# A weight tile of its own for modulation, two more down-weight tiles, and shift modulation issued inside the projection

### What is the reference?

```python
for i in range(DEPTH):                       # DEPTH = 2, D_MODEL = 1024, D_FF = 2816
    sh_m, sc_m, gt_m, sh_f, sc_f, gt_f = split(silu(cond) @ ada_w[i] + ada_b[i], 6)
    h = rmsnorm(x, g[0]) * (1 + sc_m) + sh_m
    m = fourier_mix(h) if i % 2 == 0 else attention(h)
    x = x + gt_m * rmsnorm(m, g[1])
    f = rmsnorm(x, g[2]) * (1 + sc_f) + sh_f
    x = x + gt_f * rmsnorm((silu(f @ w_gate[i]) * (f @ w_up[i])) @ w_down[i], g[3])
```

### What does the change do?

The modulation units of the first layer's last gate group, and the first four of layer 1, load into a tile of their own (`wh`) and no longer into the `w8` ring; the first four are spread over 6 calls each, where it was 5, and the pause behind them is shorter. The shift units (0, 1, 0..3) run on TensorE within the first projection, after output block 6 of token block 1, and no longer after the statistics of the norm behind it. The down weights of "s.0" alternate between the two `wd` tiles and two new ones (`wde`) in the upper halves of the memory where the prompt's hidden state lies; their first load waits for the prompt's residual update.

```diff
@@ the rings of tiles
         wm = ring("wm", [sb("wm%d" % i, o, (2, 8, 128)) for i, o in enumerate(wm_at)])
+        wh = ring("wh", [sb("wh0", O_WD + 6400, (2, 8, 128))])
+        wde = ring("wde", [sb("wde%d" % i, o + 8192, (NFC, 128)) for i, o in enumerate((O_A, O_B))])
         wd = ring("wd", [sb("wd_%d" % i, O_WD + 5632 * i, (NFC, 128)) for i in range(2)])
@@
         def mod_ring(unit):
 
+            if unit[:2] == (0, 1) and unit[2] >= 8 or unit in MODS1[:4]:
+                return wh, "wh"
             return (wm, "wm") if unit[0] == 0 and not (unit[1] == 1 and unit[2] >= 8) else (w8, "w8")
@@
         def down_ring(stg_, dc):
-            return (wdx, "wdx") if stg_ == "s.1" and dc >= 2 else (wd, "wd")
+            return (wdx, "wdx") if stg_ == "s.1" and dc >= 2 else (wde, "wde") if stg_ == "s.0" and dc % 4 >= 2 else (wd, "wd")
@@ TensorE
-            def project_first(gates):
+            def project_first(gates, shifts):
@@
-                        if blk == 1 and oc == 0:
-                            for _ in gates:
+                        if blk == 1 and oc in (0, 6):
+                            for _ in (shifts if oc else gates):
                                 pass
                 post_stat("p.f", 7, 1)
 
-            def norm_first(shifts, scales):
+            def norm_first(scales):
                 for c in range(8):
                     pre_stat("p.0", c, 0)
-                for _ in shifts:
-                    pass
                 for _ in scales:
                     pass
@@
-            project_first(mods(mod_units(0, 0, 2)))
-            norm_first(mods(mod_units(0, 1, 0)), mods(mod_units(0, 1, 1)))
+            project_first(mods(mod_units(0, 0, 2)), mods(mod_units(0, 1, 0)))
+            norm_first(mods(mod_units(0, 1, 1)))
@@ TensorE, and the same in VectorE's and GpSimd's programs
-                          chain(nothing(28), sparse(mods(mod_units(0, 1, 2)), 4), nothing(12), sparse(mods(MODS1[:4]), 7)))
+                          chain(nothing(28), sparse(mods(mod_units(0, 1, 2)), 5), nothing(8), sparse(mods(MODS1[:4]), 7)))
@@ GpSimd
             def load_down(stg_, dc):
                 name = ("dw", stg_, dc)
+                if stg_ == "s.0" and dc == 2:
+                    pool.wait_ge(*XUP.of(("p.0", 1, 7)))
```

More of the change, by code:

```diff
@@ L126, in emit @@
         for name in list(SIGS) + ["w8_%d" % i for i in range(4)] + ["wd_%d" % i for i in range(2)] + ["wx_%d" % i for i in range(4)] + \
-                ["wdx_%d" % i for i in range(6)] + ["wm_%d" % i for i in range(12)] + \
+                ["wdx_%d" % i for i in range(6)] + ["wm_%d" % i for i in range(12)] + ["wh_0"] + ["wde_%d" % i for i in range(2)] + \
                 ["stage_%d" % i for i in range(16)] + ["l_xp%d" % i for i in range(8)] + ["l_d%d" % i for i in range(4)] + ["bm_%d" % i for i in range(4)] + \
@@ L2108, in pool_program @@
                     pass
-            bg = together(chain(nothing(28), sparse(mods(mod_units(0, 1, 2)), 4), nothing(12), sparse(mods(MODS1[:4]), 7)),
+            bg = together(chain(nothing(28), sparse(mods(mod_units(0, 1, 2)), 5), nothing(8), sparse(mods(MODS1[:4]), 7)),
                           chain(nothing(30), sparse(channel_tables(), 2)))
```

### What does the profiler show before the change?

The page is one execution under the profiler, slowest core; times in us unless marked ns, Lnnn a source line. Parts: engine busy times, 40 slices in busy tenths (PEclk is TensorE's granted clock), DMA queues, the critical chain, the costliest instruction groups (busy, mean ns, idle before and its releaser), DMA issues.

```text
span 1273.5 us, 22465 instructions; the slowest of 8 cores (1259.5 to 1273.5 us)
## 1 busy us (share of the span) xinstructions
PE 1195.7 (94%) x7537; PEld 620.4 (49%) x7537; DVE 580.8 (46%) x995; ACT 582.8 (46%) x1086; POOL 153.6 (12%) x272
## 2 busy tenths in 40 slices
PE   1898998999999999999989999999999999999996
PEld 1653443445544555555545554554333444444465
DVE  1536354454254574211564343845655633418214
ACT  2456562523544554222577645764454315433122
POOL 5000034110001011101000000112111000101100
PEclk9897998999999999999999999999999999999998
DMA  9998548877466497845636643567565344858992
GB/s 202 173 169 168 129 86 166 165 157 183 81 115 115 83 155 135 137 87 86 149 84 126 143 86 66 102 117 124 92 112 89 51 81 86 138 110 126 166 250 72
DMA packets 50205, 158.00 MB, mean 124 GB/s; under 512 B 6032, under 2 KB 14384, under 8 KB 49840
## 3 DMA queue, kind: packets, MB, share of 16 engines
q0 software_dynamic: 35760, 127.97, 58.5%
q1 hardware_dynamic: 14336, 28.58, 6.7%
HBM read 265.62 MB, written 14.68 MB: 220 GB/s over the span
## 4 chain that ended last, share of the span: by engine, by line
PE 82%; DMA 7%; issue 4%; DVE 3%; ACT 3%; POOL 0%; DVEq 0%; ACTq 0%; POOLq 0%
PE ps L498 35%; PE ps L537 15%; PE ps L744 6%; PE ps L583 5%; PE ps L559 3%; PE ps L761 3%; PE ps L605 2%; DMA wd<-dW 2%; DMA wx<-guW 2%; DMA wm<-adaW 2%; PE ps L697 2%; DMA w<-guW 1%; PE ps L439 1%; PE ps L676 1%; PE ps L466 1%
## 5 line engine op out<-in xcount | busy, mean ns | idle before, releaser
L498 PE MATMUL ps<-hT_p,w 128*128 128x512 bf16 x1344 | 311.0, 385 | 10.0 <-DMA w<-guW 4.6
L498 PEld LDWEIGHTS ps<-hT_p,w 128*128 128x128 bf16 x1344 | 127.1, 99 | 172.5 <-issue 34.4
L498 PE MATMUL ps<-hT_s,w 128*128 128x512 bf16 (+1 forms) x880 | 162.8, 342 | 0.6 <-DMA w<-guW 0.6
L537 PE MATMUL ps<-act_p,wd 128*128 128x512 bf16 x704 | 155.3, 379 | 1.4 <-DMA wd<-dW 1.4
L1131 ACT ACTIVATE sg<-ps 128x512 f32<-128x512 f32 (+1 forms) x110 | 60.9, 558 | 196.5 <-PE ps L498 195.7
L1106 ACT ACTIVATE sq<-ps 128x512 bf16<-128x512 f32 (+1 forms) x107 | 58.3, 545 | 166.1 <-PE ps L537 106.1
L498 PEld LDWEIGHTS ps<-hT_s,w 128*128 128x128 bf16 x880 | 85.2, 98 | 70.5 <-issue 1.4
L1585 DVE TENSOR_TENSOR acc<-acc,sq 128x512 f32<-128x512 f32 (+1 forms) x64 | 40.2, 629 | 158.5 <-ACT sq L1106 158.5
L537 PEld LDWEIGHTS ps<-act_p,wd 128*128 128x128 bf16 x704 | 68.3, 98 | 83.0 <-issue 2.6
L1364 ACT ACTIVATE pT_s<-ps 128x512 bf16<-128x512 f32 x112 | 63.3, 597 | 55.2 <-DVE ps L1889 34.2
L1558 DVE TENSOR_TENSOR act_s<-sg,ps 128x512 bf16<-128x512 f32 (+1 forms) x66 | 40.0, 608 | 101.0 <-PE ps L498 93.8
(11 more groups left out here) (186 smaller groups left out, 1682.3 us busy)
## 6 DMA issues: line engine op xcount, KB each, us to landing
w<-guW POOLq DMA_DIRECT2D x75, 512.0 KB, 7.3
wd<-dW POOLq DMA_DIRECT2D x26, 704.0 KB, 8.3
w<-adaW POOLq DMA_DIRECT2D x28, 512.0 KB, 6.8
wm<-adaW POOLq DMA_DIRECT2D x20, 512.0 KB, 39.0
stage<-xtok_s SPq DMA_DIRECT2D x16, 512.0 KB, 11.2
w<-qkW POOLq DMA_DIRECT2D x16, 512.0 KB, 5.7
bm<-BM POOLq DMA_DIRECT2D x16, 384.0 KB, 7.6
wx<-guW POOLq DMA_DIRECT2D x11, 512.0 KB, 13.8
```

The costliest lines, as they stand in the source:

```text
L498: m = pe.matmul(b[:, 0:w], lhsT=wt[:, half, dc], rhs=hT_t[g, blk][:, dc], start=dc == 0, stop=dc == 7)
L537: m = pe.matmul(b[:, 0:w], lhsT=wt[:, fc], rhs=act_t[stg_][:, fc, cols(g, blk)], start=fc == 0, stop=fc == NFC - 1)
```

### What were the times without the change?

| what | before |
|---|---|
| time, median of 3 runs | 1275.23 us (1272.92 to 1275.89) |
| the profiled execution's own time | 1275.13 us |
| its span on the slowest core (core 6) | 1273.5 us (cores: 1259.5 to 1273.5) |
| TensorE busy | 1195.7 us, 94% of the span |
| VectorE, ScalarE busy | 580.8 us, 582.8 us |
| chain that ended last | TensorE 82%, DMA 7%, issue 4%, VectorE 3%, ScalarE 3% |

### What happened to the run time?

New time over old: 0.9979, so close to no change.

| what | before | after |
|---|---|---|
| median (runs) | 1275.69 us (19) | 1272.45 us (19) |
| ratio to before | | 0.9979, 95% interval 0.9971 to 0.9988 |
| the profiled execution: time, span of the slowest core | 1275.13 us, 1273.5 us | 1273.76 us, 1272.1 us (core 1) |
| TensorE busy | 1195.7 us | 1192.2 us |

The change makes the kernel about 2.7 us faster (0.0021 x 1275.7), about half of the 5.7 us that the prediction took off. Executions in which one die ran slow are left out throughout, and of a profile with such a die only the other die's cores 4 to 7 are read.

What follows compares the result with a forecast made beforehand. TensorE sets the pace, its matmuls broken in few places by late weight loads. 4.6 + 0.5 - 1.5 + 2.5 = 6.1 us, some perhaps lost to other cores' ends: 1275.2 less 5.7 gives 1269.5 us, range 1263.5 to 1275.5 us.

Steps and rivals of the forecast that it cites:

- The down stage: Sample's down stage: TensorE waits 3.0 us for down weights; four tiles put loads several blocks ahead, 2.5 us off.
- The gate/up stage: First gate/up stage: 4.6 us gate/up and 0.5 us modulation waits counted as gone, less 1.5 us of new waits.
- The 1.5 us for late modulation loads: First gate/up stage: new waits for the eight modulation units, whose single tile makes loads come a little late.
- the 10.4 us, six groups: First gate/up stage: lead of each modulation load, which waits for the unit six groups earlier, against a 10.94 us load.
- The shift move: Between norm statistics and scaling: 1.67 us of matmuls leave, but the projection ends 1.67 us later; counted zero.
- The path to a slower kernel: Eight modulation loads 1.5 us late hold gate/up loads: 12 us against 8 saved, 1279 us; slower by over 0.2%: 0.06.

### Why was the prediction right or wrong?

The direction was right and the time lay within the range. The size was not: the prediction took 5.7 us off, and 2.7 us came off. By terms:

**The down stage: right, and it is the main cause of the measured outcome.** The prediction took 2.5 us for the sample's down weights. With four tiles in place of two the stage fell from 62.5 us to 59.76 us, and its 352 matmuls run without a wait for a load. With these two tiles alone the kernel has a ratio of 0.9973 (0.9963 to 0.9983), 3.4 us less, which is the whole gain of the change and possibly a little more. The other two parts alone gave 1.0007 and 0.9992, neither clear of 1.

**The gate/up stage: the step that failed.** The prediction counted the 4.6 us of waits for gate/up weights and the 0.5 us for modulation weights as gone, and set 1.5 us against them for modulation loads that come late: 3.6 us to gain. The stage took 169.5 us after and 169.2 us before, so nothing was gained. The waits for modulation weights did go (1.1 us in the mean of the cores). Those for gate/up weights stayed: 2.7 us in the mean before, 3.3 us after, 1.2 to 4.5 us each in one piece. The cause before was read rightly as a load issued too late. But the tile of its own did not cure that, as all loads are issued by one engine in program order. With one tile, each modulation load waits for the unit before it, and while GpSimd stands at that wait it cannot issue the gate/up load behind, though that load's own tile is free. It went out at 188.23 us, was needed about 8 us later (TensorE stopped at 196.1 us: 200.15 less a wait of 4.0), and landed after 11.8 us. The prediction even had this mechanism, in its sentence on a slower kernel, but priced it in the sum as lateness of the modulation loads alone. With only GpSimd's order changed, so that one more gate/up load goes out ahead of each modulation load, the same load went out 71.0 us into the stage in place of 79.1 us (core 7), that wait was gone on every core, and the kernel fell from 0.9979 to 0.9951 of before. The 1.5 us for late modulation loads measured nothing. Their lead was in fact shorter than the 10.4 us, six groups, that the prediction worked with: the units lie five groups apart, 9.0 us (177.68 to 186.72 us on core 1), and the modulation load issued at 187.64 us there landed in 5.9 us.

**A wait costs more than its length.** What the sum left out is the clock. The table of windows shows it for two cores after the change (us, busy time of each engine, then TensorE's granted clock, DMA share, GB/s). Core 7 waited 4.2 us at 197 to 202 us, core 3 waited 1.4 us:

```profile
core 7: us, PE busy (x) PEld busy (x) DVE busy (x) ACT busy (x) POOL busy (x), PEclk, DMA share, GB/s
...
200.00:250.00 50.00, 48.27 (x240) 21.78 (x241) 21.86 (x25) 20.87 (x34) 6.60 (x9) 0.93 0.89 185
...
core 3: us, PE busy (x) PEld busy (x) DVE busy (x) ACT busy (x) POOL busy (x), PEclk, DMA share, GB/s
...
200.00:250.00 50.00, 50.00 (x276) 23.35 (x275) 23.57 (x27) 25.27 (x40) 6.67 (x11) 1.00 0.88 183
```

The stretch of core 7 cut smaller, in the same columns:

```profile
202.00:207.00 5.00, 5.00 (x13) 1.76 (x12) 0.00 (x0) 0.60 (x1) 0.00 (x0) 0.50 1.01 203
207.00:250.00 43.00, 43.00 (x229) 19.88 (x227) 21.05 (x24) 20.27 (x33) 5.06 (x8) 1.00 0.87 181
```

After the wait TensorE was busy throughout, but from 202 to 207 us its granted clock was 0.50, that is 1.2 GHz, the lower of its two levels. A granted clock of 0.93 over 50 us is 3.5 us of clock lost; some of it fell within the wait, and about 2.8 us were lost to matmuls (my estimate from the granted clock behind the end of the wait). The stage of this core took 171.5 us: less 4.2 us of wait and these 2.8 us it is 164.5 us, and 164.6 us is what it took on two cores without a wait when GpSimd's order was changed. All six cores with a wait of 2.8 us or more show 0.93 to 0.97 from 200 to 250 us, the two with 1.2 and 1.4 us show 1.00. Before, two cores fell in this stretch: the one that waited 3.6 us at a time (0.93), and one that waited 2.1 us and ran at 0.98; three others that waited 2.5 to 2.7 us at a time stayed at 1.00. So waits of 2 to 3 us went either way in these profiles, and the change, which joined several waits into one, had six cores fall in its profile in place of two. The Trainium skill, "TensorE: Matmul & The Clock Gate", section "HAM oscillation — how this bites in real kernels", says that a wait for a load can drop TensorE to the lower clock, so that the next tile starts slow; this case's trace agrees, with 0.50 from 202 to 207 us behind a wait of 4.2 us.

**The shift move: mis-sized, counted as zero.** The prediction reasoned that the 64 small matmuls of the shift units, 1.67 us, leave one place on the path and enter another. The stretch from the first projection to the first gate/up matmul went from 43.65 to 44.74 us, and was 44.75 us with the move alone. The place that the units left was mostly covered: VectorE was busy with three residual updates and the first shift vector until 107.05 us and then waited only 0.28 us for TensorE. The place they entered was not covered. Work moved from a covered spot to a bare one costs its length less what it uncovers: here 1.1 us in that stretch.

**The path to a slower kernel**, priced at 12 us of new waits, named modulation loads that come late eight times and hold the gate/up loads behind them. No modulation load came late after the change; a gate/up load behind one did, once per core, and cost 3.3 us of wait in the mean.

The stages add up to +1.1 + 0.3 + 0.6 - 2.7 = -0.7 us for the two profiled executions, less than the 2.7 us of the timings. A single execution varies by more than that: the gate/up stage on its longest core took 171.9 to 175.7 us in the profiles of before, after and the three parts alone, and the 0.6 us of the sample's gate/up stage, 126.5 to 127.5 us in the same five, are of that kind. The stages show where, the ratios how much.

### What carries over to other kernels?

A ring of its own takes tiles out of contention but not out of the issue order: when one engine issues all loads, a load that waits for its single tile holds back every load behind it. Order the issues by when the data is needed: one more gate/up load ahead of each modulation load was worth 3.6 us here. Before moving small work off a critical gap, look at what else fills that gap; if another engine fills it anyway, the work there was nearly free (0.28 us of 3.33 us stood bare here).

### What did the runs show of the hardware that was not expected?

Neighbouring cores (0 and 1, 2 and 3, 4 and 5, 6 and 7) did not fare alike. In a kernel whose last eight staging loads fetch an eighth of their columns, and so leave out most of those tokens' data, exactly one core of each pair (1, 3, 5, 6) waited 3.2 to 4.4 us for gate/up weights while its partner waited at most 1.0 us. The same gate/up load of 512 KB, at the same point of the program, landed after 12.00 us on core 6 and 8.36 us on core 7, and after 12.12 us on core 3 and 8.59 us on core 2. After the change the waits of the pairs are 4.1 and 4.0, 4.5 and 1.4, 4.3 and 1.2, 2.8 and 4.2 us. The whole spans show it too: over the 101 executions that are compared here, of the kernels before and after and of five variants, the two cores of a pair differ by 7.0 us in the median, two cores of different pairs by 4.5 us, and where one core of a pair is longer its partner tends to be shorter (correlations of -0.36 to -0.57 in the four pairs, -0.11 to 0.28 between all others). The two cores of a pair taking each other's transfer rate would explain it, but no run ran one core of a pair alone, so that is argued and not shown. The Trainium skill, "HBM Reference", section "Specifications (TRN2)", says that the two cores of a domain share its bandwidth; the split by neighbours would fit that, but no run here shows which cores share a domain, or the limit itself.
